# A streaming encoder layer on eight cores: norms of four tiles computed earlier in the projection, and a new order of the first six weight pairs in the feed-forward

**Profile.** One profiled execution on the slowest core, in us unless ns is written; L12 is line 12 of the kernel. 1 busy time (PEld: TensorE's weight loads), 2 busy tenths in 40 slices (PEclk: granted clock), 3 DMA queues, 4 the chain that ended last, 5 costly groups with the idle time before them and its releaser, 6 DMA issues. The chain is left out here.

```text
span 724.7 us, 12447 instructions; the slowest of 8 cores (705.0 to 724.7 us)
## 1 busy us (share of the span) xinstructions
PE 622.4 (86%) x4964; PEld 427.3 (59%) x4964; DVE 465.4 (64%) x888; ACT 394.9 (54%) x533; POOL 100.9 (14%) x165
## 2 busy tenths in 40 slices
PE   1788866999989999999879998498968988999995
PEld 1344443455545444454359887386757866888884
DVE  4673458554777655655457989686779777687523
ACT  3777656456477544443338633576575957575210
POOL 1011112321210011111010122200010111010200
PEclk9999987999999888888868999897989999999997
DMA  8972110022034023200061000399075566720001
GB/s 256 278 194 78 33 62 5 9 52 63 10 86 128 7 70 79 68 17 8 10 196 47 2 2 2 109 301 287 5 232 175 170 200 186 246 72 1 2 1 60
DMA packets 45779, 69.01 MB, mean 95 GB/s; under 512 B 3988, under 2 KB 33140, under 8 KB 45658
## 3 DMA queue, kind: packets, MB, share of 16 engines
q1 hardware_dynamic: 45722, 68.22, 31.6%
HBM read 62.70 MB, written 2.75 MB: 90 GB/s over the span
## 5 line engine op out<-in xcount | busy, mean ns | idle before, releaser
L1430 PE MATMUL z_ps<-w_in_hi_lo,normT_hi 128*128 128x512 f16 (+1 forms) x344 | 138.1, 401 | 18.7 <-ACT normT_hi L1079 9.6
L1431 PE MATMUL z_ps<-w_in_hi_lo,normT_hi 128*128 128x512 f16 (+1 forms) x344 | 138.0, 401 | 0.0
L1432 PE MATMUL z_ps<-w_in_hi_lo,normT_lo 128*128 128x512 f16 (+1 forms) x344 | 137.7, 400 | 0.0
L2742 PE MATMUL gate_up_ps<-ffn_inT_hi,w_in_hi_lo 128*128 128x264 f16 x352 | 97.8, 278 | 3.9 <-DVE act L2432 2.2
L2743 PE MATMUL gate_up_ps<-ffn_inT_lo,w_in_hi_lo 128*128 128x264 f16 x352 | 97.9, 278 | 0.0
L2744 PE MATMUL gate_up_ps<-ffn_inT_hi,w_in_hi_lo 128*128 128x264 f16 x352 | 97.9, 278 | 0.0
L1430 PEld LDWEIGHTS z_ps<-w_in_hi_lo,normT_hi 128*128 128x128 f16 x344 | 36.0, 105 | 61.3 <-issue 25.8
L1432 PEld LDWEIGHTS z_ps<-w_in_hi_lo,normT_lo 128*128 128x128 f16 x344 | 36.2, 105 | 43.5 <-issue 20.3
L1431 PEld LDWEIGHTS z_ps<-w_in_hi_lo,normT_hi 128*128 128x128 f16 x344 | 36.1, 105 | 36.1 <-issue 17.5
L2759 PE MATMUL y_ps<-act_hi,w_in_hi_lo 128*128 128x264 f16 x176 | 51.1, 291 | 6.4 <-DVE residualT L2438 6.4
L2760 PE MATMUL y_ps<-act_lo,w_in_hi_lo 128*128 128x264 f16 x176 | 51.1, 291 | 0.0
(11 more groups left out here) (397 smaller groups left out, 1489.3 us busy)
## 6 DMA issues: line engine op xcount, KB each, us to landing
x_tile<-in_x SPq DMA_DIRECT2D x18, 512.0 KB, 4.9
gate_up<-in_w_gate SPq DMA_DIRECT2D x8, 1024.0 KB, 10.8
gate_up<-in_w_up SPq DMA_DIRECT2D x8, 1024.0 KB, 14.6
down<-in_w_down SPq DMA_DIRECT2D x8, 1024.0 KB, 11.5
keys_values<-in_w_in SPq DMA_DIRECT2D x6, 1024.0 KB, 11.9
w_in_hi_lo<-in_w_out SPq DMA_DIRECT2D x4, 1024.0 KB, 12.0
w_out_hi_lo<-in_w_down SPq DMA_DIRECT2D x3, 1024.0 KB, 9.8
w_out_hi_lo<-in_w_gate SPq DMA_DIRECT2D x2, 1024.0 KB, 7.9
```

The source lines that it names most:

```text
L1430: nc.tensor.matmul(out, xh, wh, start=kc == 0, stop=False)
L1431: nc.tensor.matmul(out, xh, wl, start=False, stop=False)
L1432: last = nc.tensor.matmul(out, xl, wh, start=False, stop=kc == KC - 1)
L2742: nc.tensor.matmul(out, FH[x][:, c], nh, start=k == 0, stop=False)
```

**Starting point.**

- time, median of 3 runs: 728.62 us
- the profiled execution's own time: 726.65 us
- its span (slowest core, core 4): 724.7 us
- spans of the eight cores: 705.0 to 724.7 us
- TensorE (PE) busy: 622.4 us, 86%
- VectorE (DVE) busy: 465.4 us, 64%
- ScalarE (ACT) busy: 394.9 us, 54%
- GpSimd (POOL) busy: 100.9 us, 14%
- DMA, mean over the span: 95 GB/s

**Task.**

```python
def rms_norm(x, g):
    xf = x.astype(jnp.float32)
    y = xf * lax.rsqrt(jnp.mean(xf * xf, axis=-1, keepdims=True) + NORM_EPS)
    return (y * g.astype(jnp.float32)).astype(x.dtype)

z = jnp.einsum('bsd,dp->bsp', rms_norm(hp, g_mix), w_in)   # 1024 -> 2304: qa, ka, va, qd, kd, vd; rope on q and k
...
def swiglu(h, w_gate, w_up, w_down):
    g = jnp.einsum('bsd,df->bsf', h, w_gate)                # 1024 -> 2816
    u = jnp.einsum('bsd,df->bsf', h, w_up)
    return jnp.einsum('bsf,fd->bsd', jax.nn.silu(g) * u, w_down)
```

**Patch.** In the projection, the norm's rows of positions 3 and 5 go to a second buffer (in space that another tensor uses later), those of the others stay in the first, and squares, reciprocal root, high and low rows of positions 3 to 6 are issued one tile ahead of where they stood. The turned rows of the halo tile and of position 6 are copied out between the splits of the S weights and ahead of the halo's values, and the halo's two half products are spread over the tile's steps instead of standing together. Some squares of weights move to other places in ScalarE's order. In the feed-forward, the scales of groups 1 and 2 are computed earlier, the weights of pairs 2 and 5 are split earlier, both halves of a split stand together on ScalarE and around the adds on VectorE, group 0's adds follow both gate products of pair 1, and the load of pair 5's gate and up weights is issued ahead of pair 4's and waits for pair 2's squares instead of its split.

```diff
@@ -79,6 +79,7 @@
 HALO_AT = ORDER.index(HALO)
+NORM_AHEAD = (3, 4, 5, 6)
@@ -300,7 +301,6 @@
         NHL = g.sb("norm_hi_lo", [P, 2 * D], f16, ctx)
-        NH, NL = NHL[:, 0:D], NHL[:, D:2 * D]
@@ -344,6 +344,9 @@
         CR = L(52352, 2 * KVS * HD, f32)
+        NHX = L(4096, 2 * D, f16)
+        norm_rows = lambda n, lo: (NHX if n in NORM_AHEAD[::2] else NHL)[:, lo * D:(lo + 1) * D]
+        rows_held = lambda n: n - 2 if n in NORM_AHEAD else n - 1
@@ -631,13 +634,17 @@
                 for i in range(NPOS):
-                    if 0 < i < NPOS - 1:
+                    if i == 1 or HALO_AT < i < NPOS - 1:
                         rstd(i + 1)
+                    if i > 1 and i + 2 in NORM_AHEAD:
+                        rstd(i + 2)
...
                             rotary_add(i, c)
+                    if i == 1:
+                        rstd(i + 2)
@@ -651,8 +658,9 @@
                     if i:
-                        dve.wait_ge(tx_ok, 2 * i)
-                    nc.vector.scalar_tensor_tensor(NL, X[i % 2][:, :], ST[:, 3:4], NH, ALU.mult, ALU.subtract).then_inc(lo_ok, 1)
+                        dve.wait_ge(tx_ok, 2 * rows_held(i) + 2)
+                    nc.vector.scalar_tensor_tensor(norm_rows(i, 1), X[i % 2][:, :], ST[:, 3:4], norm_rows(i, 0), ALU.mult, ALU.subtract)\
+                        .then_inc(lo_ok, 1)
@@ -969,17 +977,15 @@
                     window = u1 is not None or u2 is not None
-                    if 1 < i < NPOS - 1 and kind(i) != "halo" and not window:
+                    if HALO_AT < i < NPOS - 1 and not window:
...
                     if i == HALO_AT - 1:
-                        weight_scale(2)
-                        for k in range(KC):
-                            weight_lo("S", k)
-                            other_scales(2, k)
+                        norm_lo(i + 2)
...
                             other_scales(2, KC + k)
+                        xT_lo_out(i + 1)
@@ -998,10 +1004,16 @@
                         rotary(i, c[0])
+                    if i > 1 and i + 2 in NORM_AHEAD and i < HALO_AT - 1:
+                        norm_lo(i + 2)
                     if i == HALO_AT - 1:
-                        xT_lo_out(i + 1)
+                        weight_scale(2)
+                        for k in range(KC):
+                            weight_lo("S", k)
+                            other_scales(2, k)
+                            if k == 2:
+                                xT_lo_out(i + 1)
                     if kind(i) == "halo":
-                        xT_lo_out(i + 1)
@@ -1041,6 +1053,8 @@
                         key_lo(i)
+                    if i == 1:
+                        norm_lo(3)
@@ -1049,8 +1063,6 @@
                         q_lo_diff(i)
-                    if i + 1 < NPOS and kind(i + 1) == "halo":
-                        norm_lo(i + 2)
@@ -1064,13 +1076,13 @@
                     if i:
-                        act.wait_ge(tx_ok, 2 * i - 1)
+                        act.wait_ge(tx_ok, 2 * rows_held(i) + 1)
                         act.wait_ge(lo_ok, i)
-                    nc.scalar.activation(NH.bitcast(bf16), X[i % 2][:, :], ACT.Square, scale=D ** -0.5, accum_out=ST[:, 0:1]).then_inc(stat_ok, 1)
+                    nc.scalar.activation(norm_rows(i, 0).bitcast(bf16), X[i % 2][:, :], ACT.Square, scale=D ** -0.5, accum_out=ST[:, 0:1]).then_inc(stat_ok, 1)
...
                     act.wait_ge(rs_ok, i + 1)
-                    nc.scalar.activation(NH, X[i % 2][:, :], ACT.Copy, scale=ST[:, 3:4]).then_inc(hi_ok, 1)
+                    nc.scalar.activation(norm_rows(i, 0), X[i % 2][:, :], ACT.Copy, scale=ST[:, 3:4]).then_inc(hi_ok, 1)
@@ -1262,13 +1274,16 @@
                     window = u1 is not None or u2 is not None
-                    if 1 < i < NPOS - 1 and kind(i) != "halo" and not window:
+                    if HALO_AT < i < NPOS - 1 and not window:
                         squares(i + 1)
+                        norm_hi(i + 1)
+                    if 1 < i < HALO_AT:
+                        squares(i + 2)
                         if i == 3:
-                            slice_squares("QD", 0, 10, 8)
-                        norm_hi(i + 1)
-                        if i == 3:
-                            slice_squares("QD", 1, 11, 9)
+                            slice_squares("QA", 1, 9, 7)
+                    if kind(i) == "halo":
+                        for k in range(2):
+                            weight_hi("QA", k)
@@ -1284,25 +1299,30 @@
                         kT_out(i - 1)
+                    if 1 < i < HALO_AT:
+                        norm_hi(i + 2)
...
                         xT_hi_out(i + 1)
+                        squares(i + 2)
+                    if i == 3:
+                        slice_squares("QD", 0, 10, 8)
                     if i == HALO_AT - 1:
+                        key_hi(i)
...
                             weight_hi("S", k)
-                        key_hi(i)
-                        xT_hi_out(i + 1)
-                        squares(i + 2)
-                    if kind(i) == "halo":
-                        for k in range(2):
-                            weight_hi("QA", k)
-                    if "S" in c:
-                        values_out(i, "S")
+                            if k == 2:
+                                xT_hi_out(i + 1)
...
                         xT_hi_out(i + 1)
+                        values_out(i, "S")
...
                             weight_hi("QD", k)
+                            if k == 4:
+                                values_out(i + 1, "S")
+                    elif "S" in c and i > HALO_AT + 1:
+                        values_out(i, "S")
@@ -1321,14 +1341,16 @@
                         key_hi(i)
-                    if i == 0:
-                        norm_hi(2)
+                    if i < 2:
+                        norm_hi(i + 2)
...
                         slice_squares("QA", 0, 8, 6)
+                    if i == 3:
+                        slice_squares("QD", 1, 11, 9)
@@ -1341,10 +1363,6 @@
                         cache_squares(1, 6, 10)
-                    if i == 2:
-                        slice_squares("QA", 1, 9, 7)
-                    if i == HALO_AT - 1:
-                        norm_hi(i + 2)
@@ -1366,9 +1384,9 @@
                     pe.wait_ge(hi_ok, i + 1)
-                    turn(bank(("XH", i)), lambda k: NH[:, k * P:(k + 1) * P], KC, tx_ok)
+                    turn(bank(("XH", i)), lambda k: norm_rows(i, 0)[:, k * P:(k + 1) * P], KC, tx_ok)
                     pe.wait_ge(lo_ok, i + 1)
-                    turn(bank(("XL", i)), lambda k: NL[:, k * P:(k + 1) * P], KC, tx_ok)
+                    turn(bank(("XL", i)), lambda k: norm_rows(i, 1)[:, k * P:(k + 1) * P], KC, tx_ok)
@@ -1518,7 +1536,7 @@
                         nonlocal done
-                        upto = max(1, (step + 1) * len(halves) // 9) if i == 1 or len(halves) > 2 else 2
+                        upto = max(1, (step + 1) * len(halves) // 9)
@@ -2159,6 +2177,7 @@
 FIRST_DOWNS = [0, 0] + [YB] * (NG - 2)
+SPLIT_AHEAD = tuple(p for p, *_ in FGROUPS[3:] if p - KEEP < FGROUPS[2][0])
@@ -2257,7 +2276,8 @@
                         sp.wait_ge(yo_ok, KC)
-                    if p >= HOLD:
+                        sp.wait_ge(part_ok, 2 * EARLY_PAIR + 1)
+                    elif p >= HOLD:
@@ -2280,8 +2300,12 @@
                 load_down(EARLY_PAIR)
+                load_gate_up(EARLY_PAIR + HOLD)
+                load_gate_up(EARLY_PAIR + 2)
                 load_down(EARLY_PAIR + 1)
-                for p in range(EARLY_PAIR + 2, PAIRS):
+                load_down(EARLY_PAIR + 2)
+                load_down(EARLY_PAIR + HOLD)
+                for p in range(EARLY_PAIR + HOLD + 1, PAIRS):
@@ -2460,9 +2484,10 @@
                 split_lo(0, 1)
-                for d in range(KC // 2 + 2, KC):
-                    residual(d)
+                residual(KC // 2 + 2)
                 down_max(1)
+                residual(KC - 1)
+                scales(1)
@@ -2470,48 +2495,56 @@
                 ffn_in_lo(KC - 1)
-                scales(1)
...
                 act_mul(0, 0)
+                scales(2)
+                act_mul(0, 1)
                 down_lo(0)
-                act_mul(0, 1)
-                for gr in range(1, NG):
-                    pairs, nxt = FGROUPS[gr], FGROUPS[gr + 1] if gr + 1 < NG else ()
+                split_lo(EARLY_PAIR, 0)
+                act_mul(1, 0)
+                split_lo(EARLY_PAIR, 1)
+                down_lo(1)
+                act_mul(1, 1)
+                for d in range(KC):
+                    add(0, d)
+                    if d == 1:
+                        down_max(EARLY_PAIR + 1)
+                    if d == 4:
+                        down_max(EARLY_PAIR + 2)
+                down_lo(EARLY_PAIR)
+                for gr in range(2, NG):
+                    pairs, nxt, after = (FGROUPS[n] if n < NG else () for n in range(gr, gr + 3))
...
```

(71 more changed lines are left out.)

**Predicted.** TensorE's supply of operands, not TensorE itself, was taken to bound the kernel at both places. Gains of 6 + 5.5 + 1, about 12.5 us of 728.6, gave 716 us, 8 times in 10 between 708 and 725.

**Effect.** New time over old: 0.9455, so faster.

The changed kernel takes 689.19 us (median of 4 runs, 687.75 to 690.5) beside 728.5 us before (4 runs): a ratio of 0.9455, 95% interval 0.9429 to 0.9481. One thing is needed to read these numbers: every execution of the kernel before whose clocks are on record has some pairs of cores (0 and 1, 2 and 3, ...) with a mean granted clock near 0.91 instead of 0.95, in the profile because it stays near 0.81 for about 160 us, and no execution of the changed one has.

What follows compares the result with a forecast made beforehand.

Steps and rivals of the forecast that it cites:

- The projection, 6 us: Projection: norms one tile ahead and copies ahead of weight splits remove some 10 us of TensorE waits, 6 us kept.
- The feed-forward, 5.5 us with 1 us for the clock: Feed-forward: earlier pair 2 split and pair 5 load, less VectorE's 3 us, keep 5 to 6 us; faster clock 1 us.
- Pair 5's earlier load, 3 us of the feed-forward's term: Feed-forward: loading pair 5 earlier takes about 3 of the 7.7 us TensorE waits at the sums.
- The clock, 1 us: Matmuls: fewer TensorE pauses raise the granted clock, which ran at 0.77 in 530 to 545 us; worth 1 us.
- The other side: Feed-forward: scales of pairs 3 and 4 come 9 us late, losing the projection's gain; near 732 us; slower at 0.09.

**Why the prediction was wrong.**

The direction was right, and so was the reading that TensorE waits for operands at both places. The forecast was a gain of 12.5 us, and 39 us came. The steps one by one:

- **The projection, 6 us.** Forecast: norms a tile ahead and copies ahead of the splits take away most of the 9.6 us for the copied norms and half of the 3.4 us for the halo's values, some 10 us, of which 4 us are lost again behind the splits. Measured: 8 us (with the projection's part alone the cores at an undisturbed clock took 699.5 instead of 707.4 us). The waits fell from 9.6 to 1.0 and from 3.4 to 2.4 us, 9.6 us together as forecast, but new ones of 3.9, 1.7 and 1.6 us came, and all listed waits of the stretch fell by 5 us only (17.5 to 12.4 us). The rest came with the clock, which rose from 0.80 to 1.00 from 90 to 105 us: on core 0 the idle time of the projection fell by 5.3 us and the busy time of the same instructions by 3.2 us. So the term was 2 us too small, the new waits took back about what was deducted (5 us beside 4), and the part for the halo's values was a little too large. Spreading the halo's product halves had no part in it (with them put together again the kernel took 688.47 us).
- **The feed-forward, 5.5 us with 1 us for the clock.** Forecast: the 5.5 us wait at the adds goes and 3 of the 7.7 us at the sums, and VectorE gives 3 us back. Measured: 15.5 us on cores at an undisturbed clock (with the feed-forward's part alone they took 691.9 instead of 707.4 us). The error lies in two steps. Nothing was given back: on core 0 the waits at the adds and at the sums fell by 9.8 us and all idle time of this part by 10.1 us, and VectorE, busy 97.9 us of 120 us before and 106.4 us after, had the room. And the clock gave more than was put down: the busy time of the same instructions fell by another 2.8 us. Putting back one wait of 6.5 us cost 7.2 us, with a lower clock around it. This is one of two mis-sized terms. The Trainium skill ("TensorE: Matmul & The Clock Gate", "HAM oscillation") says that pauses of TensorE make the next matmuls run at the cold clock; the trace agrees, with a granted clock of 0.77 in the 15 us around the wait put back.
- **Pair 5's earlier load, 3 us of the feed-forward's term.** Measured: some 2 us (with this load back behind pair 4's the kernel took 691.49 us). The forecast put the waits at the sums down to weights that come late; with the load put back they were 1.9 us on core 0, not 4.9 us, so most of them did not hang on the place of this load.
- **The clock, 1 us.** This is the step that failed most. I took the granted clock for something that only pauses lower, and counted 1 us for it. On core 0, which never had the 0.81, the clock alone was worth 5.3 us (busy time 599.3 to 594.0 us for the same instructions). And in the kernel before the clock also stood at 0.81 on pairs of cores for about 160 us in which TensorE was busy over 90% of the time (147.3 of 158 us on core 4), and by the mean clocks the same happened in all 14 further runs of it (33 of 56 pairs); such a core took 724.1 us and one without it 707.4 us, and the metric is the slowest core. The slice row of the page showed it (a row of 8s from about 235 us on, over the end of the projection, where TensorE is busy 59.57 of 60 us), and so did the spans, 705.0 us at a clock of 0.950 beside 724.7 us at 0.911. The prediction used neither. In the changed kernel no pair had it in 4 runs, and none in 8 runs of the variants of it with the halo's halves or pair 5's load put back.
- **The other side** (732 us by late scales of pairs 3 and 4) did not occur; of the waits at the sums the largest one left in the profiles of cores 0 and 4 is 4.4 us, on core 4.

So the main cause, in numbers: some 24 us are order (707.4 to 683.4 us in the mean of undisturbed cores; 8 from the projection, 15.5 from the feed-forward), and some 15 us are the stretch at 0.81, which vanished with the whole change (0 of 16 pairs, 0 of 32 in two variants of it) and nearly so with the feed-forward's new order. That order alone had it in 2 of 16 pairs, the projection's alone in 16 of 24. The Trainium skill ("TensorE: Matmul & The Clock Gate", "Seeing it yourself") names a third clock state of 13/16, that is 0.8125, from a peak-current limiter that takes a whole die while several of its cores run dense matmuls. The level agrees with the trace's 0.81. The rest does not, and the measurement decides here: pairs of cores had it, it ended after 160 us while the work went on (core 4 was busy 26.88 of the 30 us from 400 us on, at a clock of 1.00), and the denser of the two kernels was free of it.

What remains open is why the order of the feed-forward decides on it. In the profile of before the stretch began at 54 and 237 us, long ahead of the feed-forward in the same execution; with the projection's part alone it began near 524 us, 4 us after some 7 us at a clock of 0.57 behind a wait of 5.5 us in the feed-forward. The pause at the adds is not the whole trigger: put back into the changed kernel it brought the stretch to 3 of 24 pairs, and moving only the adds in the kernel before left it to 3 of 20 pairs (3 of 5 runs) with a lowered clock of 0.81 to 0.85 still there. So that one move made it about as rare among pairs as the whole new feed-forward did; only with both parts did it stay away altogether. How the cores' executions lie to each other in time was not seen. Which of the other moves matters was not tried. The cause of the stretch itself stays open.

**What to carry to other kernels.**

Before costing a change, read spans and granted clock of all cores: where they fall into groups, the time of the slowest core holds a term that no wait on it explains, and the gain of order is to be read from the cores at full clock. Price a wait on TensorE at its length plus what the lower clock behind it costs (here the busy time of the same instructions fell by 2.8 us where 10.1 us of idle time went). Deduct from a gain only what a row shows to be full: here 3 us were deducted for VectorE, and it had the room. To free a consumer that waits for an operand, move its whole chain (scales, high half, low half), not the last link: with the adds alone moved, one wait of 5.5 us became two of 3.2 and 2.9 us.

**What the runs showed of the hardware.**

- A granted clock of 0.81 for about 160 us on pairs of cores, in different stages, with TensorE busy 147 to 161 us of 158 to 162 us. By the mean clocks it set in in 33 of 56 pairs of the kernel before, in 16 of 24 with a new projection, in 2 of 16 with a new feed-forward, in 0 of 48 with both (the changed kernel and two variants). In 60 us of it, with the projection's part alone, a TensorE busy all the time did 446 matrix instructions where one at 1.00 did 537.
- It costs a core 16 to 23 us: in the mean 724.1 beside 707.4 us in the kernel before, 715.3 beside 699.5 us with the projection's part alone, 731.1 beside 711.5 us with only the adds moved, and 714.0 beside 690.6 us in a run with the wait put back. In the profile before, core 4 was busy 23.1 us longer than core 0 and its span is 19.7 us longer, so idle time absorbed little of it.
- In two executions some pairs of cores lost 30 to 38 us (728.0 beside 691.9 us in the one run of the new feed-forward alone that had it). Their mean clocks are lower too, 0.87 to 0.90 instead of 0.91; by an estimate from these means and the level of 0.81 they stood at it for some 210 to 350 us. No profile shows such an execution.
